# Samples' weights turned first, page gathers at the head of a step, and the head bias added by ScalarE

## The edit

- The samples' weights are turned first (they were last), and VectorE copies them first.
- The page values are a function of their own, `page_values`, run at the end of the step in which the weights were turned; before, they were part of `values`, one step later. A new semaphore `page_done` tells of them.
- GpSimd issues the gathers at the head of step j, when `page_values(j-2)` is done; before, it issued them behind its products, once `values(j-2)` was done.
- For slots 9 to 16 (`s >= KEPT`) the bias matmul is gone; ScalarE makes one sigmoid for each head and sign, with the head's bias as its operand (16 activations of 128x128 in place of 4 of 128x512).

```diff
+            misc(at["head_bias"][:, 0, :], a["sb_bias"].to_broadcast([P, H]))
...
+            act.activation(at["head_bias"][:, 1, :], at["head_bias"][:, 0, :], ACT.Copy, scale=-1.0)
...
                 for u in range(2):
                     pe.wait_ge((wT0_ready, wT1_ready)[u], s)
-                    pe.matmul(pZ[u][:], at["ones_rows"][:], at["bias_rows"][:, 512 * u:512 * u + 512], start=True, stop=False, skip_group_check=True)
                     if s < KEPT:
+                        pe.matmul(pZ[u][:], at["ones_rows"][:], at["bias_rows"][:, 512 * u:512 * u + 512], start=True, stop=False, skip_group_check=True)
...
             def turn(s):
+                pe.wait_ge(wx_ready, s + 1)
+                pe.transpose(pX[:, XB_W:XB_W + P], stop[:, X_S, 0:P], ident)
+                pe.transpose(pX[:, XB_W + P:XB_W + 2 * P], stop[:, X_H, 0:P], ident).then_inc(w_turned, 1)
                 for u in range(2):
                     pe.wait_ge(w_ready, 2 * s + u + 1)
                     for i in range(4):
                         last = pe.transpose(pZ[u][:, i * P:i * P + P], stop[:, 4 * u + i, 0:P], ident)
                     last.then_inc(w_turned, 1)
-                pe.wait_ge(wx_ready, s + 1)
-                pe.transpose(pX[:, XB_W:XB_W + P], stop[:, X_S, 0:P], ident)
-                pe.transpose(pX[:, XB_W + P:XB_W + 2 * P], stop[:, X_H, 0:P], ident).then_inc(w_turned, 1)
+
+            def page_values(s):
+
+                pe.wait_ge(wTx_ready, s + 1)
+                if s == 0:
+                    pe.matmul(pS[:], zero[:, 0:P], zero[:], start=True, stop=False, skip_group_check=True)
+                for g in range(GROUPS):
+                    rows = slice(32 * g, 32 * g + 32)
+                    last = pe.matmul(pS[rows, :], wT[:, H * P + 32 * g:H * P + 32 * g + 32], at["vpage"][:, s % 2, g, :], start=False, stop=False, skip_group_check=True)
+                last.then_inc(page_done, 1)
...
+                if 1 <= j <= NSLOT:
+                    page_values(j - 1)
...
+                        elif s >= KEPT:
+
+                            for to, sign, done in ((go, -1, go_ready), (stop, 1, stop_ready)):
+                                for r in range(HP):
+                                    bias = at["head_bias"][:, int(sign < 0), 2 * r + u:2 * r + u + 1]
+                                    last = act.activation(to[:, HP * u + r, 0:P], z[:, r, :], ACT.Sigmoid, scale=sign * QK_SCALE, bias=bias)
+                                last.then_inc(done, 1)
...
-                    dve.wait_ge(w_turned, 3 * j - 1)
+                    dve.wait_ge(w_turned, 3 * j - 2)
                     if j >= 2:
                         dve.wait_ge(sums_done, j - 1)
+                    dve.tensor_copy(wT[:, H * P:H * P + 2 * P], pX[:, XB_W:XB_W + 2 * P]).then_inc(wTx_ready, 1)
+                    dve.wait_ge(w_turned, 3 * j)
                     dve.tensor_copy(wT[:, 512:1024], pZ[1][:]).then_inc(wT1_ready, 1)
-                    dve.wait_ge(w_turned, 3 * j)
-                    dve.tensor_copy(wT[:, H * P:H * P + 2 * P], pX[:, XB_W:XB_W + 2 * P]).then_inc(wTx_ready, 1)
...
             for j in steps:
+                if 2 <= j < NSLOT:
+
+                    pool.wait_ge(page_done, j - 1)
+                    load_pages(j)
...
-                if 2 <= j < NSLOT:
-
-                    pool.wait_ge(sums_done, j - 1)
-                    load_pages(j)
```

More of the change, by code:

```diff
@@ L160, in attention_inputs @@
         "q_halo": sb("q_halo", [P, HP, 32]), "q_sample": sb("q_sample", [P, HP, 32]),
-        "masks": sb("masks", [P, NMASK, P], BF16), "kg": sb("kg", [P, 1]), "bias": sb("bias", [P, 2]),
+        "masks": sb("masks", [P, NMASK, P], BF16), "kg": sb("kg", [P, 1]), "bias": sb("bias", [P, 2]), "head_bias": sb("head_bias", [P, 2, H]),
         "bias_rows": sb("bias_rows", [96, 2 * DSB], BF16), "ones_rows": sb("ones_rows", [96, P], BF16),
@@ L288, in project @@
         bias_step, row_ready, halved = sem("p_bias_step"), sem("p_row_ready"), sem("p_halved")
-        MISC = 16 * 16
+        MISC = 17 * 16
         k_rows, v_rows = slice(64, 64 + TS), slice(32, 32 + TS)
@@ L789, in attend @@
         wT0_ready, wT1_ready, wTx_ready = (sem("s_" + n) for n in ("wT0_ready", "wT1_ready", "wTx_ready"))
-        sums_done = sem("s_sums_done")
+        sums_done, page_done = sem("s_sums_done"), sem("s_page_done")
         ada_done, ada_added, filled = sem("s_ada_done"), sem("s_ada_added"), sem("s_filled")
@@ L873, in scores @@
                     for u in range(2):
-                        last = pe.matmul(pZ[u][:, r * P:r * P + P], queries(s, 2 * r + u), kT[half(u), s % 2, r, :], start=False, stop=r == HP - 1,
+                        last = pe.matmul(pZ[u][:, r * P:r * P + P], queries(s, 2 * r + u), kT[half(u), s % 2, r, :], start=s >= KEPT, stop=r == HP - 1,
                                          skip_group_check=True)
@@ L913, in values @@
                 if s == 0:
-                    for bank in (pO, pS, pH):
+                    for bank in (pO, pH):
                         pe.matmul(bank[:], zero[:, 0:P], zero[:], start=True, stop=False, skip_group_check=True)
@@ L923, in values @@
                                   start=False, stop=False, skip_group_check=True)
-                for g in range(GROUPS):
-                    rows = slice(32 * g, 32 * g + 32)
-                    pe.matmul(pS[rows, :], wT[:, H * P + 32 * g:H * P + 32 * g + 32], at["vpage"][:, s % 2, g, :], start=False, stop=False, skip_group_check=True)
                 for r in range(HP):
@@ L1032, in _ @@
                             act.wait_ge(scanned, 3 * s - 2 + u)
-                            act.wait_ge(w_turned, 3 * s - 2 + u)
+                            act.wait_ge(w_turned, 3 * s - 2 + (u + 1) % 3)
                         z = pX[:, 0:2 * P] if u == 2 else pZ[u][:]
@@ L1054, in _ @@
                 if 1 <= j <= NSLOT:
-                    act.wait_ge(w_turned, 3 * j - 2)
+                    act.wait_ge(w_turned, 3 * j - 1)
                     if j >= 2:
@@ L1261, in _ @@
                     load_again("k_slots", kT[:, NPROJ % 2, :, :].rearrange("p r q -> p (r q)"), k_again)
-                if 2 <= j < NSLOT:
-                    pool.wait_ge(sums_done, j - 1)
-                    load_pages(j)
                 if j == NPROJ:
+                    pool.wait_ge(sums_done, NPROJ - 1)
                     for n in range(2):
```

## What the kernel has to compute

```python
def _sb_block(q_blk, qpos_blk, k, v, k_pos, sb_bias):
    z = jnp.einsum('bqhd,bkhd->bhqk', q_blk, k) * (HEAD_DIM ** -0.5)
    z = z + sb_bias[None, :, None, None]
    mask = k_pos[None, :] < qpos_blk[:, None]
    log1m = jnp.where(mask, jax.nn.log_sigmoid(-z), 0.0)
    suffix = lax.cumsum(log1m, axis=3, reverse=True)
    between = jnp.concatenate([suffix[..., 1:], jnp.zeros_like(suffix[..., :1])], axis=-1)
    a = jnp.where(mask, jnp.exp(jax.nn.log_sigmoid(z) + between), 0.0)
    return jnp.einsum('bhqk,bkhd->bqhd', a, v)
```

## The kernel as it stood

| what | value |
|---|---|
| median of 3 executions | 794.67 us (790.02 to 796.0) |
| the profiled execution's own time | 795.05 us |
| its span, slowest core (core 2) | 793.5 us |
| spans of the 8 cores | 774.1 to 793.5 us |
| TensorE matmul busy | 666.2 us (84%) |
| TensorE weight load busy | 527.0 us (66%) |
| VectorE busy | 407.8 us (51%) |
| ScalarE busy | 300.6 us (38%) |
| GpSimd busy | 287.9 us (36%) |
| granted TensorE clock, mean of core 2 | 0.920 |
| bytes moved by DMA | 137.94 MB, 174 GB/s |

### Profiler output for the unedited kernel

One profiled execution on the slowest core, in us unless ns is written; L12 is line 12 of the kernel. 1 busy time (PEld: TensorE's weight loads), 2 busy tenths in 40 slices (PEclk: granted clock), 3 DMA queues, 4 the chain that ended last, 5 costly groups with the idle time before them and its releaser, 6 DMA issues. The chain is left out here.

```text
span 793.5 us, 14200 instructions; the slowest of 8 cores (774.1 to 793.5 us)
## 1 busy us (share of the span) xinstructions
PE 666.2 (84%) x4908; PEld 527.0 (66%) x4911; DVE 407.8 (51%) x623; ACT 300.6 (38%) x530; POOL 287.9 (36%) x265
## 2 busy tenths in 40 slices
PE   3551999769998989899897997636869999998998
PEld 1141843547775757677675765425859999998998
DVE  1200385546665664646564655125655777778420
ACT  1121458523331333213332322013657666664430
POOL 0000120042443343434443443133545666654530
PEclk9865999689998999999998999667989999999999
DMA  8996112175577777666665545353644565654640
GB/s 265 338 302 180 50 40 68 54 222 157 157 227 214 221 240 229 202 214 196 215 193 183 163 163 199 104 173 111 200 135 144 183 191 175 176 169 147 191 143 21
DMA packets 38424, 137.94 MB, mean 174 GB/s; under 512 B 6722, under 2 KB 9666, under 8 KB 34388
## 3 DMA queue, kind: packets, MB, share of 16 engines
q1 hardware_dynamic: 24660, 101.83, 40.9%
q0 software_dynamic: 9376, 34.08, 13.7%
q10 hardware_dynamic: 4320, 1.14, 0.7%
HBM read 131.08 MB, written 5.95 MB: 173 GB/s over the span
## 5 line engine op out<-in xcount | busy, mean ns | idle before, releaser
L124 POOL TENSOR_TENSOR k_w_lo<-k_raw,k_w_hi 128x1024 fp32r<-128x1024 f32 (+1 forms) x47 | 112.2, 2393 | 74.8 <-ACT k_w_hi L116 74.7
L116 ACT ACTIVATE k_w_hi<-k_raw 128x1024 fp32r<-128x1024 f32 (+1 forms) x76 | 78.0, 1035 | 58.0 <-PE f_pB L1394 42.4
L1392 PE MATMUL f_pB<-a_in_parts,k_w_hi 128*128 128x264 f32 x312 | 90.0, 288 | 0.6 <-PEq L754 0.6
L1393 PE MATMUL f_pB<-a_in_parts,k_w_hi 128*128 128x264 f32 x312 | 88.9, 285 | 0.0
L1394 PE MATMUL f_pB<-a_in_parts,k_w_lo 128*128 128x264 f32 x312 | 88.9, 285 | 0.0
L1220 POOL DMA_INDIRECT a_pages<-in_cache_kv,a_page_rows x64 | 62.2, 971 | 54.7 <-PE s_pH L929 29.6
L1128 DVE TENSOR_TENSOR_SCAN s_left<-s_go,s_seed 128x516 f32<-128x516 f32 (+1 forms) x51 | 53.5, 1069 | 33.3 <-ACT s_go L1037 25.7
L124 DVE TENSOR_TENSOR k_w_lo<-k_raw,k_w_hi 128x1024 fp32r<-128x1024 f32 (+1 forms) x29 | 48.4, 1672 | 41.7 <-ACT k_w_hi L116 41.7
L1392 PEld LDWEIGHTS f_pB<-a_in_parts,k_w_hi 128*128 128x128 f32 x312 | 59.3, 190 | 1.0 <-issue 0.8
L1393 PEld LDWEIGHTS f_pB<-a_in_parts,k_w_hi 128*128 128x128 f32 x312 | 59.4, 190 | 0.1
L1394 PEld LDWEIGHTS f_pB<-a_in_parts,k_w_lo 128*128 128x128 f32 x312 | 59.1, 189 | 0.0
(11 more groups left out here) (329 smaller groups left out, 1636.3 us busy)
## 6 DMA issues: line engine op xcount, KB each, us to landing
k_raw<-in_w_up SPq DMA_DIRECT2D x44, 512.0 KB, 4.2
k_raw<-in_w_ada SPq DMA_DIRECT2D x16, 1024.0 KB, 9.1
k_raw<-in_x_slots SPq DMA_DIRECT2D x16, 512.0 KB, 8.4
k_raw<-in_x_rows SPq DMA_DIRECT2D x16, 512.0 KB, 8.9
k_raw<-in_w_down SPq DMA_DIRECT2D x16, 512.0 KB, 4.3
a_pages<-in_w_ada SPq DMA_DIRECT2D x2, 2048.0 KB, 22.6
a_pages<-in_w_qug SPq DMA_DIRECT2D x2, 2048.0 KB, 20.6
p_wkv<-in_w_kv SPq DMA_DIRECT2D x4, 1024.0 KB, 18.0
```

What stands on the lines that cost most here:

```text
L116: act.activation(k["w_hi"][:, u % SPLIT, 0:n], k["raw"][:, u % RAW, 0:n], ACT.Copy).then_inc(k["stream"]["hi_ready"], 1)
L124: eng.tensor_tensor(k["w_lo"][:, u % SPLIT, 0:n], k["raw"][:, u % RAW, 0:n], k["w_hi"][:, u % SPLIT, 0:n], ALU.subtract).then_inc(done, 1)
L1392: pe.matmul(to[:, 0:wide], wh, hi[:, kt, :], start=start, stop=False)
L1393: pe.matmul(to[:, 0:wide], wh, lo[:, kt, :], start=False, stop=False)
```

## A guess before measuring

The prediction took TensorE, nearly always busy except for page-gather waits, as the bound. On the slowest core -39 + 6 - 4 - 3 = -40 us, of which 37 was taken off: about 758 us, range 745 to 772.

## Measured

New time over old: 0.9504, so faster.

The changed kernel took 752.97 us (median of 3, 750.26 to 755.86) against 794.67 us before: the ratio is 0.9504, with a 95% interval of 0.9397 to 0.9611, so 41.7 us or 5% faster. The forecast was 758 us, in a range of 745 to 772.

What follows compares the result with a forecast made beforehand.

Steps and rivals of the forecast that it cites:

- The main cause: Attention steps: TensorE's waits for page gathers ahead of the sample scores, 39 us on core 2, all expected to go.
- Why the gathers were late: Next slot's gathers: issued only after the step's values, their buffer still being read; GpSimd had waited 16.46 us in one step.
- how much sooner the gathers start: Gathers issued at the step's head, with the buffer read a step earlier: over 10 us sooner.
- What is given back: Exposed chain in the last steps, samples turned first and a new copy wait before the page values: 6 us lost.
- the short sigmoids: Per-head sigmoids on ScalarE: sixteen take 4.3 us against 2.4 for four, 1.9 us more a slot, showing in slots 14 and 16.
- The bias matmuls: Sixteen TensorE bias matmuls of at most 0.38 us go; overlapped, about 4 us saved.
- The slow clock: Score matmuls after a long wait took 1.93 us against 1.08; fewer waits give back perhaps 3 us.
- From the slowest core to the metric: Other cores had less to lose, so of 40 us on the slowest core 37 was taken off the time.
- The rival: Early gathers delay token and modulation loads at the step's head; 3 us in each of 14 steps, about 802 us; slower 0.02.

## Looking back

### Why the prediction was right, and where it was not

**The main cause.** TensorE had waited for page gathers, 39.2 us on the slowest core and 24.2 us on the core with the shortest span, and behind the longer waits it had run at a lower clock; the change took all of that away. The changed kernel has no such wait on any core. With only the gathers, the page values and the turning order changed, and the head bias left on TensorE, two executions took 752.1 and 753.0 us, against 752.97 for the whole change. The kernel before with the gathers of slots 2 to 16 left out took 748.8 us against 792.8, and its steps between slots 1 and 14 are as long as those of the changed kernel, but for the bias matmuls. The prediction named this wait, expected all 39 us of it to go, and it went.

**Why the gathers were late: half right.** The prediction said that they are issued only after the step's values, because their buffer is still being read. That was read from a step in which GpSimd had waited 16.46 us for the values. The gathers that landed too late for slots 3 to 15 came from plain steps, in which the first gather's idle time was 0.16 to 0.31 us, released by nothing but its place: it stood behind the two products in GpSimd's order. The runs show both parts. With the buffer released early but the gathers still behind the products, the kernel took 810.7 us, and core 2 had 43.9 us of page waits; only slot 16's wait went. Early release is needed for the place at the step's head: the kernel before with its gathers moved ahead of the products could start them only 5.7 us after the scores, after waiting 1.3 to 1.7 us for the values. And the place is what makes a plain step short. Why a gather issued late also took long to land (8.9 to 12.2 us for the fourth, right ahead of the next step's loads, against 6.1 to 7.6) is not settled, and the prediction did not count it.

**What the place at the head is worth beside other early places: not seen.** The prediction counted only how much sooner the gathers start. Four issues hold GpSimd for about 5 us. Where they were put right ahead of the products, in the kernel before and in the changed one, every page wait of those steps went as well, but each step took 21.1 to 21.2 us instead of 19.6 (18.8 to 19.2 from slot 8 on), and the kernels took 819.1 and 800.8 us beside 811.2 on the same chip. At the head GpSimd still stood idle for 4.8 to 5.7 us ahead of its first gather in the changed kernel, and its first product followed the scores as closely as before, so the gathers cost its products nothing.

**What is given back: 6 us was forecast, 4.5 us is seen, mostly from another cause.** The step from slot 14 to 15 is 2.8 us longer and that from slot 0 to 1 is 1.7 us longer, on core 2. The prediction laid most of its 6 us on the short sigmoids in the last slots. On ScalarE they cost what was said: sixteen take 4.2 us from the first start to the last end where four took 2.1, against a forecast of 1.9 us more; there is luck in it, as each is recorded with 0.35 to 0.48 us and not 0.27, and they overlap. But with them taken out again the step from 14 to 15 still took 13.2 to 14.3 us, not less, and with them alone, in the old order, 10.9 to 11.4 us on six of eight cores, where it had been 10.8 to 11.5 on seven. They show behind slot 16, where TensorE waits for what follows the samples' product: 3.2 us after the change, 2.3 us with the bias left on TensorE. What lengthens the step from 14 to 15 is the turning order together with the page values; no run parts the two. Before, TensorE turned the first four heads at 489.43 us (core 2), while the other products were still being made. Now, here on core 5, everything waits for the samples' product, which is the last to be ready, and the page values stand ahead of the next scores:

```profile
465.83 1.26 POOL L1277 TENSOR_TENSOR s_stop<-s_stop,s_left 128x512 f32<-128x512 f32 x1 [1.90 <-DVE s_left L1146]
466.39 0.99 DVE L1152 TENSOR_TENSOR s_stop<-s_stop,s_left 128x256 f32<-128x256 f32 x1 [0.17 <-DVE s_left L1146]
...
467.52 0.45 PE L899 MATMUL s_pX<-k_const,s_stop 128*128 128x128 f32 x1 [1.81 <-DVE s_stop L1152]
...
467.98 1.06 PE L905 MATMUL a_out_bank<-k_const,s_stop 128*128 128x128 f32 x4
468.83 1.06 PE L905 MATMUL s_pZ<-k_const,s_stop 128*128 128x128 f32 x4
...
469.82 1.75 PE L915 MATMUL s_pS<-a_pages,s_wT 128*32 128x512 f32 x8
```

**The bias matmuls: 4 us was forecast, about 2.4 us came.** Steps from slot 8 on take 18.8 us and not 19.2, over six steps. Alone, this part of the change brought nothing (795.0 us against 792.8, within the noise), and the page waits stayed at 39.0 us on the slowest core.

**The slow clock: 3 us was forecast, about 11 us came** on core 2: 8 us beyond the waits up to slot 14, and 2.7 us in the step from slot 15 to 16, which took 24.8 us with a wait of 8.77 and takes 13.3 without gathers. This is the term that was sized too small. With it the parts of core 2 are -39.2 for the waits, -10.7 for the clock, -2.4 for the bias and +4.5 given back, -47.8 against the -46.3 us that were measured; the forecast had -40. It could have been read before: a step with a wait of 3.48 us was 6.2 us longer than its neighbours. That the time fell inside the range, with this term at less than a third of its size, is owed to the range and to the waits' being by far the largest term.

**From the slowest core to the metric.** Of the 40 us forecast for the slowest core 3 us was taken off, since the other cores had less to lose. The metric fell by 41.7 us, core 2 by 46.3 and core 7 by 27.1; all cores now end within 3.2 us. The rival, that the early gathers delay the loads of the next tokens and modulation weights, did not come true: the gathers do land later now (median 10.7 us from an issue to its landing, 6.3 before), yet some 10 us ahead of their need, and the steps of slots 1 to 8 took 138.1 us, no longer than the 138.4 of the kernel with no gathers there.

### What to carry to other kernels

Before a late load is laid on the buffer that it waits for, look at what released its issue: "issue" with 0.2 us of idle time means that it only stands too late in its engine's own order. Then find the stretch where the issuing engine is idle, and free the buffer early enough for that place; moving the issue to any earlier place can trade the wait for the load for a wait for the work that it pushed back. Here the trade was almost even: up to slot 14 the page waits and the clock behind them had cost 26.6 us on core 2, and the gathers right ahead of the products made the same stretch 23.3 to 25.8 us longer than in the changed kernel (cores 0 and 1). And price a wait of TensorE by the whole length of the step against its quiet neighbour: the lower clock behind waits of 3.5 to 4.1 us added 1.5 to 2.6 us each, while waits of 1.4 and 2.0 us added 0.1.

### What the runs showed of the hardware that was not expected

- The landing of a gather depends on what else is under way. With gathers of 512 KB each at the head of the step, beside the 2 MB of the token and modulation loads, the last landing came 10.7 to 12.4 us after the last issue on core 2 in 13 of 15 steps (7.9 and 6.5 us in the others); with the gathers between the key inversion and the products it came 5.1 to 6.4 us after it (core 0, the six steps whose landings the trace shows). The Trainium skill ("DMA: Bandwidth & Descriptors", "SWDGE vs HWDGE vs iDMA") says that inside each DMA engine the queues of both kinds of issue are served in turns; the traces fit that, and no run here isolates it.
- The granted clock has a third value beside full and half. In the kernel with the gathers behind the products, core 4 ran its first seven steps at 0.81 to 0.83 with no page wait in them, 22.2 to 23.5 us each instead of 19.6 to 20.2, and was the slowest core. Three windows of that core, columns as above:

```profile
254.00:277.00 23.00, 23.00 (x166) 16.62 (x167) 13.68 (x18) 6.63 (x12) 8.83 (x10) 0.81 0.67 209
277.00:300.00 23.00, 23.00 (x167) 16.62 (x169) 13.68 (x18) 6.74 (x12) 8.81 (x10) 0.81 0.71 209
393.00:411.00 18.00, 18.00 (x149) 13.24 (x149) 11.21 (x14) 8.57 (x23) 9.80 (x10) 1.00 0.41 134
```

  The Trainium skill ("TensorE: Matmul & The Clock Gate", Part 1) tells of a limiter at 13/16 of the clock, 81.2%, when three or more cores of a die run dense matmuls. The value agrees with the 0.81 here; but all eight cores were at work in all runs, and in the changed kernel core 2 shows 1.00 in its steps between slots 1 and 14.
- Short activations overlap. Sixteen sigmoids of 128x128 follow each other 0.25 us apart, though each is recorded with 0.35 to 0.48 us. ScalarE's timeline on core 5 after the change, four to a row:

```profile
472.86 1.14 ACT L1055 ACTIVATE s_go<-a_out_bank,a_head_bias 128x128 f32<-128x128 f32 x4 [3.07 <-PE s_pZ L876]
473.87 1.16 ACT L1055 ACTIVATE s_stop<-a_out_bank,a_head_bias 128x128 f32<-128x128 f32 x4
474.87 1.19 ACT L1055 ACTIVATE s_go<-s_pZ,a_head_bias 128x128 f32<-128x128 f32 x4
475.86 1.23 ACT L1055 ACTIVATE s_stop<-s_pZ,a_head_bias 128x128 f32<-128x128 f32 x4
```

  The four rows end 4.2 us after the first began (477.09 against 472.86), so the sum of their durations, 4.7 us, is too much. The Trainium skill ("ScalarE: Activation LUTs", "What ACT_TABLE_LOAD costs") gives 280 ns and 0.833 ns a column for an activation with a bias operand, and an overlap of about 93 ns; an estimate by that is 0.29 us from one to the next, and the traces show 0.25.
